# A hybrid attention/state-space layer on eight cores: four of six modulation rows computed in the norm stage, and gating placed among the V projection's groups

### What is the reference?

```python
mod = jax.nn.silu(c) @ w_ada[l] + b_ada[l]                    # (2048) x (2048 x 12288)
shift_m, scale_m, gate_m, shift_f, scale_f, gate_f = jnp.split(mod[:, None, :], 6, axis=-1)
h = rms_norm(x, norm_mix_g[l]) * (1.0 + scale_m) + shift_m
proj = h @ w_in[l]
q, k, v, xs, z, bmat, cmat, dt_raw = jnp.split(proj, split_at, axis=-1)
attn = rms_norm(moba_attention(q, k, v, rel_bias), attn_norm_g[l])
ssm = ssd_mixer(xs, z, bmat, cmat, dt_raw, ...)
mix = jnp.concatenate([attn, ssm], axis=-1) @ w_out[l]
x = x + gate_m * mix
h = rms_norm(x, norm_ffn_g[l]) * (1.0 + scale_f) + shift_f
x = x + gate_f * conv_ffn(h, w_up[l], conv_ffn_w[l], conv_ffn_b[l], w_down[l])
return rms_norm(x, final_norm_g)

# inside moba_attention: which three blocks of 256 keys a query sees besides its own
k_mean = jnp.mean(k_blocks, axis=3)
gate = jnp.einsum('bhqd,bhnd->bhqn', qc, k_mean)
gate = jnp.where(jnp.arange(nb) < blk, gate, -jnp.inf)
_, sel = lax.top_k(gate, n_sel)                               # n_sel = 3
```

### What was edited?

The first stage computes only rows 0 and 1 of the modulation (shift and scale of the first norm). Rows 2 to 5 become 64 steps (one 1 MB tile of weights and four matmuls each); two steps follow each of the 32 tiles of the norm stage, with two weight buffers, loads on the GpSimd queue, and a 1024-wide row buffer that serves both halves of a row in turn. In the attention stage Q is projected before V, the casts of the Q and V weights change places between ScalarE and VectorE, and the gating of tile i follows group i of the V projection, with its mask transpose one group later and two mask buffers.

```diff
-        for m in range(6):
+        for m in range(2):
             T.dma("sync", tmp0[0:1, :], b_ada[0:1, m * D:(m + 1) * D], tmp0B, w=[tmp0B])
             for k in range(16):
...
                  r=[tmpB], w=[gsB_])
 
         load_gs(gs_m, gsB, sh_m, 0, 0, 1, xt[0], xtB[0])
+        wA2 = [A.f32(2048), A.f32(2048)]
+        wA2B = [Buf("wA2a"), Buf("wA2b")]
+        tmpb = A.f32(1024)
+        tmpbB = Buf("tmpb")
+        gsteps = []
+        for m in range(2, 6):
+            for k in range(16):
+                def kstep(m=m, k=k):
+                    sl = (m * 16 + k) % 2
+                    T.dma("gpsimd", wA2[sl], w_ada_v[:, k, m * D:(m + 1) * D], wA2B[sl], w=[wA2B[sl]])
+                    for cchunk in range(4):
+                        aps, apb = ACCP[cchunk]
+                        T.op("tensor", lambda e, aps=aps, cchunk=cchunk: e.matmul(aps[0:1, :], sc_silu[:, k:k + 1], wA2[sl][:, cchunk * 512:(cchunk + 1) * 512], start=(k == 0), stop=(k == 15)),
+                             r=[wA2B[sl], miscB], w=[apb], sig=(cchunk == 3))
+                    if k == 15:
+                        for half in range(2):
+                            T.dma("gpsimd", tmpb[0:1, :], b_ada[0:1, m * D + half * 1024:m * D + (half + 1) * 1024], tmpbB, w=[tmpbB])
+                            for c2 in range(2):
+                                aps, apb = ACCP[half * 2 + c2]
+                                T.op("vector", lambda e, aps=aps, c2=c2: e.tensor_tensor(out=tmpb[0:1, c2 * 512:(c2 + 1) * 512], in0=aps[0:1, :], in1=tmpb[0:1, c2 * 512:(c2 + 1) * 512], op=ALU.add),
+                                     r=[apb], w=[tmpbB])
+                            T.dma("gpsimd", modv[m:m + 1, half * 1024:(half + 1) * 1024], tmpb[0:1, :], tmpbB, r=[tmpbB])
+                gsteps.append(kstep)
 
         def norm_tile(x_ap, xB, gs, sh, gsB_, vcol, out16, out16B, st, junkbig):
             T.op("vector", lambda e: e.memset(st[:, 0:1], 0.0), w=[statB])
...
                 T.dma("sync", xt[t % 2], xl_t[t + 1], xtB[t % 2], w=[xtB[t % 2]])
             norm_tile(xt[sl], xtB[sl], gs_m, sh_m, gsB, vtile[:, t:t + 1], h16[t % 2], h16B[t % 2], stat, junkbig)
             transpose_to(h16[t % 2], h16B[t % 2], hTv, hTB[t], t * 128)
+            for _ in range(2):
+                if gsteps:
+                    gsteps.pop(0)()
+        assert not gsteps
         phase_done(1)
 
         A.off = baseB
...
-        negm = A.f32(16)
+        negm2 = [A.f32(16), A.f32(16)]
+        negm2B = [Buf("negm0"), Buf("negm1")]
...
             load_w(wk16, wkB, COL_K + h * 128, eng="vector")
-            load_w(wv16, wvB, COL_V + h * 128, eng="scalar")
-            load_w(wq16, wqB, COL_Q + h * 128, eng="vector")
+            load_w(wq16, wqB, COL_Q + h * 128, eng="scalar")
+            load_w(wv16, wvB, COL_V + h * 128, eng="vector")
             T.dma("sync", biasT.rearrange("p (o q) -> p o q", o=5), btiles[h].rearrange("o k q -> k o q"), biasB, w=[biasB])
...
-            for tg in range(8):
-                ps, pb = ps_s()
...
-            sub_done("v%d" % h)
...
-            for qi in range(NOWN):
+
+            def gate_mm(qi):
                 qt = OWN0 + qi
                 blk = qt // 2
                 mi = blk - 11
+                ng = negm2[qi % 2]
                 ps, pb = ps_m()
-                T.op("tensor", lambda e, ps=ps, qi=qi: e.matmul(ps[:, 0:16], q32[:, qi * 128:(qi + 1) * 128], ksum, start=True, stop=True), r=[qB, ksB], w=[pb])
-                T.op("vector", lambda e, ps=ps, mi=mi: e.tensor_tensor(out=gw[:, 0:16], in0=ps[:, 0:16], in1=mk5[:, mi * 16:(mi + 1) * 16], op=ALU.add), r=[pb, miscB], w=[gwB])
+                T.op("tensor", lambda e: e.matmul(ps[:, 0:16], q32[:, qi * 128:(qi + 1) * 128], ksum, start=True, stop=True), r=[qB, ksB], w=[pb])
+                T.op("vector", lambda e: e.tensor_tensor(out=gw[:, 0:16], in0=ps[:, 0:16], in1=mk5[:, mi * 16:(mi + 1) * 16], op=ALU.add), r=[pb, miscB], w=[gwB])
                 T.op("vector", lambda e: e.max(out=gw[:, 16:24], in_=gw[:, 0:16]), w=[gwB])
                 T.op("vector", lambda e: e.tensor_scalar(out=gw[:, 24:25], in0=gw[:, 18:19], scalar1=-1e29, scalar2=None, op0=ALU.max), w=[gwB])
                 T.op("vector", lambda e: e.tensor_scalar(out=gw[:, 32:48], in0=gw[:, 0:16], scalar1=gw[:, 24:25], scalar2=None, op0=ALU.is_ge), w=[gwB])
-                T.op("vector", lambda e: e.tensor_scalar(out=negm, in0=gw[:, 32:48], scalar1=-1.0, scalar2=-NEG, op0=ALU.add, op1=ALU.mult), w=[gwB])
-                T.op("vector", lambda e, blk=blk: e.memset(negm[:, blk:blk + 1], 0.0), w=[gwB])
+                T.op("vector", lambda e: e.tensor_scalar(out=ng, in0=gw[:, 32:48], scalar1=-1.0, scalar2=-NEG, op0=ALU.add, op1=ALU.mult), r=[gwB], w=[negm2B[qi % 2]])
+                T.op("vector", lambda e: e.memset(ng[:, blk:blk + 1], 0.0), w=[negm2B[qi % 2]])
+
+            def gate_tr(qi):
+                ng = negm2[qi % 2]
                 ps2, pb2 = ps_m()
-                T.op("tensor", lambda e, ps2=ps2: e.transpose(ps2[0:16, 128:256], negm, ident32), r=[gwB, cstB], w=[pb2])
-                T.op("vector", lambda e, ps2=ps2, qi=qi: e.tensor_copy(out=negmT[0:16, qi * 128:(qi + 1) * 128], in_=ps2[0:16, 128:256]), r=[pb2], w=[negB])
+                T.op("tensor", lambda e: e.transpose(ps2[0:16, 128:256], ng, ident32), r=[negm2B[qi % 2], cstB], w=[pb2])
+                T.op("vector", lambda e: e.tensor_copy(out=negmT[0:16, qi * 128:(qi + 1) * 128], in_=ps2[0:16, 128:256]), r=[pb2], w=[negB])
+
+            for tg in range(8):
+                ps, pb = ps_s()
+                for tt in range(4):
+                    t = tg * 4 + tt
+                    for kc in range(16):
+                        T.op("tensor", lambda e, ps=ps, kc=kc, t=t, tt=tt: e.matmul(ps[:, tt * 128:(tt + 1) * 128], hTv[:, kc, t * 128:(t + 1) * 128], wvv[:, kc, :], start=(kc == 0), stop=(kc == 15)),
+                             r=[wvB, hTB[t]], w=[pb], sig=(kc == 15 and tt == 3))
+                T.op("vector", lambda e, ps=ps, tg=tg: e.tensor_copy(out=Vv[:, tg * 4:(tg + 1) * 4, 0:128], in_=ps[:, :].rearrange("p (t c) -> p t c", t=4)), r=[pb], w=[VB])
+                gate_mm(tg)
+                if tg >= 1:
+                    gate_tr(tg - 1)
+            gate_mm(8)
+            gate_tr(7)
+            gate_tr(8)
             sub_done("gate%d" % h)
             for (qt0, nq) in chunks:
                 W = nq * 128
```

### What did one profiled run look like?

One profiled execution on the slowest core, in us unless ns is written; L12 is line 12 of the kernel. 1 busy time (PEld: TensorE's weight loads), 2 busy tenths in 40 slices (PEclk: granted clock), 3 DMA queues, 4 the chain that ended last, 5 costly groups with the idle time before them and its releaser, 6 DMA issues.

```text
span 6611.7 us, 60433 instructions; the slowest of 8 cores (6530.2 to 6611.7 us)
## 1 busy us (share of the span) xinstructions
PE 3934.9 (60%) x21674; PEld 1940.6 (29%) x21936; DVE 1829.9 (28%) x3228; ACT 1391.3 (21%) x2280; POOL 174.6 (3%) x65
## 2 busy tenths in 40 slices
PE   4782158878787878443343343343155888887782
PEld 0111133444344434222122122222022444443331
DVE  1004531111111111233333334343133444432003
ACT  0002213222322232222122122122111222221111
POOL 0000000000000000000000000000000000000002
PEclk9885575676567656666665666666577899877996
DMA  4663321011101100100100100100423334334444
GB/s 151 225 237 102 91 64 31 3 30 31 31 3 30 31 25 3 40 1 5 41 1 6 40 1 8 39 1 20 145 80 105 95 96 102 92 92 106 124 126 173
DMA packets 446894, 434.73 MB, mean 66 GB/s; under 512 B 16364, under 2 KB 415212, under 8 KB 420588
## 3 DMA queue, kind: packets, MB, share of 16 engines
q1 hardware_dynamic: 404924, 345.86, 18.3%
q10 hardware_dynamic: 41676, 85.00, 3.8%
HBM read 396.17 MB, written 34.65 MB: 65 GB/s over the span
## 4 chain that ended last, share of the span: by engine, by line
PE 54%; DVE 18%; ACT 10%; DMA 9%; issue 7%; DVEq 1%; ACTq 0%; POOL 0%; SPq 0%; POOLq 0%
PE ps L873 10%; PE ps L592 6%; PE ps L280 5%; PE ps L917 5%; PE ps L463 4%; DMA arena<-w_in 4%; PE ps L486 4%; DVE arena L605 4%; PE ps L422 3%; PE ps L461 3%; PE ps L411 2%; PE ps L818 2%; PE ps L636 2%; PE ps L867 2%; DVE arena L323 1%
## 5 line engine op out<-in xcount | busy, mean ns | idle before, releaser
L873 PE MATMUL ps<-arena 128*128 128x512 bf16 x2733 | 700.5, 415 | 6.3 <-issue 1.5
L592 PE MATMUL ps<-arena 128*128 128x512 bf16 x1684 | 415.6, 411 | 213.9 <-DVE arena L576 155.0
L475 ACT ACTIVATE arena<-ps,arena 128x512 bf16<-128x512 f32 (+1 forms) x576 | 338.8, 590 | 572.8 <-PE ps L463 570.6
L337 PE MATMUL ps<-arena 128*128 128x128 bf16 x800 | 93.2, 309 | 605.9 <-DVE arena L326 432.7
L280 PE MATMUL ps<-arena 128*1 128x512 f32 x768 | 344.3, 612 | 168.3 <-DMA arena<-w_ada 168.3
L873 PEld LDWEIGHTS ps<-arena 128*128 128x128 bf16 x2816 | 295.1, 106 | 373.6 <-issue 175.1
L486 PE MATMUL ps<-arena 128*128 128x129 bf16 x2048 | 337.4, 303 | 83.3 <-ACT arena L473 44.1
L917 PE MATMUL ps<-arena 128*128 128x512 bf16 x1378 | 324.2, 394 | 74.5 <-ACT arena L908 72.8
L463 PE MATMUL ps<-arena 16*128 16x512 bf16 (+1 forms) x672 | 343.1, 510 | 23.5 <-ACT arena L475 14.4
L611 PE MATMUL ps<-arena 128*128 128x128 f32 x256 | 68.2, 420 | 478.8 <-ACT arena L608 478.8
L461 PE MATMUL ps<-arena 128*128 128x512 bf16 (+1 forms) x616 | 328.0, 532 | 0.0
(11 more groups left out here) (170 smaller groups left out, 4291.6 us busy)
## 6 DMA issues: line engine op xcount, KB each, us to landing
arena<-w_up SPq DMA_DIRECT2D x88, 1024.0 KB, 10.1
arena<-w_ada ACTq DMA_DIRECT2D x48, 1024.0 KB, 6.7
arena<-w_ada SPq DMA_DIRECT2D x48, 1024.0 KB, 6.7
arena<-w_in SPq DMA_DIRECT2D x48, 1024.0 KB, 5.7
arena<-w_down SPq DMA_DIRECT2D x16, 2816.0 KB, 16.2
arena<-xl SPq DMA_DIRECT2D x41, 1024.0 KB, 5.6
arena<-w_out SPq DMA_DIRECT2D x16, 1024.0 KB, 4.9
arena<-btiles SPq DMA_DIRECT2D x8, 1280.0 KB, 8.7
```

Source lines behind the costliest of these rows:

```text
L475: T.op("scalar", lambda e: e.activation(out=PT[sl][:, 0:W], in_=ps[:, 0:W], func=AF.Exp, bias=rb31[:, h:h + 1]), r=[pb, smB], w=[PTB[sl]])
L592: T.op("tensor", lambda e, kc=kc, ps=ps, wv_=wv_: e.matmul(ps[:, :], wv_[:, kc, :], hTv[:, kc, tc * 512:(tc + 1) * 512], start=(kc == 0), ...
L873: T.op("tensor", lambda e, ps=ps, kc=kc, wv_=wv_, half=half: e.matmul(ps[:, :], wv_[:, kc, :], h2Tv[:, kc, 128 + half * 512:128 + (half + ...
```

### What were the times without the change?

| what | value |
|---|---|
| time, median of 2 runs | 6719.35 us (6695.14 to 6743.57) |
| profiled execution, its own time | 6613.48 us |
| span of its slowest core (core 4) | 6611.7 us |
| TensorE matmuls busy | 3934.9 us (60%) |
| VectorE busy | 1829.9 us (28%) |
| ScalarE busy | 1391.3 us (21%) |
| GpSimd busy | 174.6 us (3%) |
| modulation stage | 62.9 to about 518 us |
| norm stage | about 518 to 895 us |
| mean granted TensorE clock, 60 to 200 us | 0.93 of full |
| mean granted TensorE clock, 560 to 850 us | 0.50 of full |
| DMA traffic, 60 to 200 us | 240 GB/s |

### What was expected?

Modulation was taken as TensorE passes plus drain and refill, the norm stage as a serial VectorE/ScalarE chain. -302 + 72 + 48 - 96 = -278 us, from 6719 to 6441 us, range 6330 to 6590.

### Did it help?

Change in run time: -5.2%.

The changed kernel takes 6281.01 us (median of 11 runs, 6232.1 to 6488.06), the kernel before 6700.42 us in the runs taken beside it (median of 10, 6575.83 to 6795.35). The ratio is 0.9475, 95% interval 0.9423 to 0.9527: faster by 5.3%, about 352 us. The ratio is taken from executions in which no die ran clearly longer than the other at a lower clock, while the medians and ranges of times here take all executions, so the two medians alone lie further apart (419 us).

A forecast was written before the change was run, and what follows sets the result against it.

The forecast's parts named there:

- the removed passes: Modulation stage: four of six passes over 1 MB weight tiles go away, -302 us.
- the row ends: Norm stage: each of four k = 15 steps serializes adds, store and second bias load through one buffer, 12 us each, +48 us.
- the ordinary tiles: Norm stage: two added steps and 3 MB of weights bring each tile from 11.26 to 13.5 us, +72 us.
- the gating: Attention stage: gates interleaved with V groups; of 30 us a head 18 remain, saving 12 us x 8 heads, about -96 us.
- The other side: Norm stage: clock stays at half, weights arrive slowly, 24 us a tile, half the gating gain lost: 6830 us; slower 0.04.

### Why was the prediction right, and which terms were off?

**The direction and the structure of the sum held; the gain came out larger.** The changed kernel is faster by 5.3% (ratio 0.9475, interval 0.9423 to 0.9527), where 4.1% (-278 us) was forecast. That the sum came so near is partly luck: the removed passes and the row ends were taken too favourably, by 14 and 21 us, the ordinary tiles and the gating too unfavourably, by 59 and 37 us, and a part of these errors cancels. The main cause is that four of six modulation passes left a stage in which nothing else ran, and went under a norm chain that left TensorE nearly idle; in the attention stage the gates went under the V projection in the same way. The first saved 288 us and cost 83 in the norm stage, the second saved 133. The modulation half of the change alone took the kernel from 6749.2 to 6517.0 us, the attention half alone to 6595.4 us, and by stage durations (medians over the cores) the halves add: -209 and -131 us, against -338 us for both.

**Four passes removed, forecast -302 us: measured -288.** The term was nearly right. It was read on the slowest core, whose passes needed 75.5 us each, where the four passes took 287 to 301 us on the eight cores. And the loads behind the modulation stage now take longer: in core 7's chain 12.9 us for the stored modulation row, with the first two weight loads running beside it, and 9.6 for the first token tile, where the kernel before had 7.0 and 6.8.

**A norm tile takes 13.5 instead of 11.26 us, forecast +72 us: this step failed.** It was sized from traffic: 3 MB a tile at the 240 GB/s seen in the modulation stage. That figure was what the modulation stage had asked for, not what the memory could give; TensorE was the longer part of its passes (57.8 of 75.5 us). A stretch inside one pass of the kernel before, on the core of its page, already showed more (TensorE busy for all of its 40 us, the last number is GB/s):

```profile
160.00:200.00 40.00, 40.00 (x94) 7.81 (x93) 0.00 (x0) 0.00 (x0) 0.00 (x0) 1.00 0.86 265
```

With the row ends left out the same loads ran at 251 GB/s and a tile took 11.9 us on average. With no loads at all ordinary tiles took 10.8 to 11.5 us, and the norm stage was 34 us shorter than in the changed kernel. So ordinary tiles cost some 7 us over the whole stage on core 7 (28 intervals of 11.5 us against 11.3) and 13 us as the median of the cores, not 72. The forecast was right that the weight matmuls would raise the clock: it went from 0.50 to 0.88 in this stage. It didn't take the next step, that the chain itself contains transposes; at the higher clock they took 1.05 instead of 1.87 us, and an undisturbed tile became 0.4 us shorter than before.

The Trainium skill's page "DMA: Bandwidth & Descriptors", section "Issuing engines are not separate DMA queues", says that transfers started from different engines share the same 16 DMA engines and interleave. The trace agrees: with two weight loads issued by GpSimd within 1 us of it, core 7's load of the modulation row, issued by SyncE, took 12.9 us instead of the 7.0 of the kernel before.

**The four row ends cost 12 us each, forecast +48 us: the mechanism was right, the size too small.** An interval with a row end takes 27 to 30 us on core 7, where the kernel before takes 11.3, and the end of the stage 15 us more than before: 15 to 19 us each, 69 us in all as the median of the cores. Leaving the row ends out shortened the norm stage from 448.2 to 389.8 us. The forecast counted the adds and the trip through the one buffer; in the first row end these take 2.9 and 6.0 us, less than its 12. It left out the wait in front of them: VectorE sat 8.5 us until the last matmuls were done, and 5.7 us of that remained when no weights were loaded. What hurts is where the adds stand: VectorE runs in order, so a wait for work that the norm doesn't need stops the chain that sets the stage. Together the two terms were forecast at +120 us and measured at +83.

**The gating, forecast -96 us: measured -133.** The picture was right: with Q ahead of V but the gates still in turn, the attention stage was back at 1805.6 us, against 1816.0 before and 1682.9 with the change, so it is the interleaving that pays. The size was too small: the forecast let eight pauses of 1.6 us and a tail of 5 us remain out of 30, 18 us in all. In the trace six pauses of 1.28 us remain, one of 0.18 (the first group has no transpose behind it), and a tail of 1182.21 - 1175.93 = 6.3 us behind the last V group: 14 us. They remain of 31.5 us, since the new order also hides the scaling and copying of q, which used to stand between Q and the first gate (about 2 us a head with the order alone changed). V, Q and gates went from 67.9 to 50.7 us a head. A small part of this is the clock: while the gates ran in turn on core 7 (959 to 990 us) the granted clock was 0.55, with TensorE busy for 8.4 of 31 us, and in the interleaved stretch (722 to 772 us) 0.97. With the gates in turn a gate product took 0.59 us, and 0.38 where it came straight behind the dense Q matmuls. From these rows I estimate 8 x 0.21 = 1.7 us of the 17 a head.

The remaining pause was put down to the PSUM bank that gate products and transposes share, behind VectorE's V copy. That was right: with the transposes in another bank a group took 3.87 instead of 4.88 us, and the attention stage 1623.8 instead of 1682.9 us. The Trainium skill's page "PSUM — Partial Sum Buffer", section "PSUM bank collisions raise a hardware error", wants accesses of two engines kept apart by bank and partition quadrant, even where they touch different columns. Here the two tiles lie in different columns of one bank, so by that page the tracker's wait is one that the kernel needs. Another bank removed it; no run here let the two engines meet in a bank.

**The other side** (half clock, slow loads, 24 us a tile, 6830 us) needed TensorE to stay at 1.2 GHz and the weights to come slowly. The extra matmuls raised the clock themselves: 0.50 with TensorE busy for 60 of 365 us, 0.88 with 284 of 441. The loads ran at 222 GB/s, and a tile took 13.4 us on average with the row ends counted in.

### What carries over to other kernels?

- Work moved under a serial chain is nearly free as long as no engine of that chain has to wait for it. Look for the few instructions that the chain's engine runs for it (here sixteen short adds, at four places): they cost 58 us and the 64 MB of loads 34; under the 512 added matmul instructions alone an ordinary tile took no longer than before.
- A traffic figure from another stage is no limit of the memory unless that stage was waiting for memory all the time. Ask what the stage asked for before it is used as a limit: here 240 GB/s was a mean over loads and pauses, and stretches of 251 and 265 GB/s were seen.
- Where a small product and a small transpose share a PSUM bank, the second waits for the reader of the first and for whatever stands before that reader in its queue. One more bank was worth 59 us here.

### What did the runs show of the hardware?

A chain of ScalarE and VectorE work got faster because TensorE was given more to do: with TensorE busy for 60 of 365 us its granted clock stood at 0.50 and 16 transposes took 1.87 us; with 284 of 441 us it stood at 0.88 and they took 1.05, which brought the tile from 11.26 to 10.85 us. The shortest interval between tiles was 10.85 us in every kernel run with the added matmuls, also in the one with nearly all weight loads left out, and 11.25 us in the two without them. The norm stage moved 222 GB/s in the changed kernel and 251 GB/s with the row ends left out, all eight cores running; 40 us inside a modulation pass of the kernel before moved 265 GB/s. A small load is slow behind large ones: at core 7's four row ends the first 4 KB bias load, started while 1 MB loads were in flight, landed after 4.7 to 8.6 us, and the second, with none of its core in flight, after 1.7 to 3.2 us.
